# First norm of a two-layer trunk: the weight vector applied per partition while turned blocks leave PSUM

### What is the reference?

```python
def rms_norm(x, g):
    y = x * lax.rsqrt(jnp.mean(x * x, axis=-1, keepdims=True) + NORM_EPS)
    return y * g

for i in range(2):                       # x is 256 tokens x 1024, all float32
    h = rms_norm(x, attn_norm[i])
    c_q, c_kv, k_r, q_d, k_d, v_d, g_mla, g_dil = jnp.split(h @ w_in[i], split_at, axis=-1)
    ...                                  # two attention branches, then SwiGLU (layer 0) or experts (layer 1)
```

### What was edited?

The weight vector is loaded as 8 rows of 128 values, turned once by TensorE into one column for each block k, and applied per partition when a turned block leaves PSUM: ScalarE writes `hi` = weight * block, VectorE writes `lo` = weight * block - `hi`. x comes in three transfers (256, 256 and 512 columns) and is turned block by block, not multiplied before. The order on ScalarE and VectorE is blocks and units in turn, and the squares for the mean stand between units 5, 6 and 7. Slabs 2 and 3 are loaded without their unused columns. The small loads on GpSimd's queue wait for the last block and not for the last product.

```diff
-            sp.dma_start(xs[:, :, 0:CH], xv[:, :, 0:CH]).then_inc(x_in, 16)
-            sp.dma_start(gain[:, 0:CH], attn_norm[0, 0:CH].partition_broadcast(P)).then_inc(gain0_in, 16)
+            sp.dma_start(gain8[:], attn_norm[0].rearrange("(k p) -> k p", p=P)).then_inc(g8_in, 16)
+            sp.dma_start(xs[:, :, 0:256], xv[:, :, 0:256]).then_inc(x_in, 16)
             sp.dma_start(raw[:, 0, 0:2 * LW], stream[0, :, 0:2 * LW]).then_inc(raw0_in, 16)
+            sp.dma_start(xs[:, :, 256:CH], xv[:, :, 256:CH]).then_inc(x0b_in, 16)
             sp.dma_start(raw[:, 0, 2 * LW:4 * LW], stream[0, :, 2 * LW:4 * LW]).then_inc(raw_in[0], 16)
             sp.dma_start(raw[:, 1, 0:4 * LW], stream[1, :, 0:4 * LW]).then_inc(raw_in[1], 16)
             sp.dma_start(xs[:, :, CH:D], xv[:, :, CH:D]).then_inc(x1_in, 16)
-            sp.dma_start(gain[:, CH:D], attn_norm[0, CH:D].partition_broadcast(P)).then_inc(gain1_in, 16)
...
             for s in range(2, RAW):
-                load(s, stream[s])
+                if s < U_V // 2:
+                    sp.dma_start(raw[:, s, 0:4 * LW], stream[s, :, 0:4 * LW]).then_inc(raw_in[s], 16)
+                else:
+                    load(s, stream[s])
...  (GpSimd)
-            g.wait_ge(layers[0].n1.hn, 4)
+            g.wait_ge(x0_lo, KD)
...  (ScalarE)
-                    hT_round(y.n1, 0)
-                    split_to(b + 4, **kw)
-                    hT_round(y.n1, 1)
+                    for k in range(KD):
+                        a.wait_ge(x0_tr, k + 1)
+                        a.activation(hT_hi[:, k, :], ps[:, first_bank(k), 0:S], ACT.Copy, scale=gainT[:, k:k + 1]).then_inc(x0_hi, 1)
+                        split_to(b + (0, 2, 2, 4, 4, 4, 4, 4)[k], **kw)
+                    split_to(b + 6, **kw)
                     square(y.n1, 0)
+                    split_to(b + 7, **kw)
                     square(y.n1, 1)
...  (VectorE)
-                    v.wait_ge(x_in, 16)
-                    v.wait_ge(gain0_in, 16)
-                    x_gain(y.n1, 0)
-                    x_gain(y.n1, 1)
-                    hT_rest(y.n1, 0)
-                    split_to(b + 1, dyn)
-                    v.wait_ge(x1_in, 16)
-                    v.wait_ge(gain1_in, 16)
-                    x_gain(y.n1, 2)
-                    x_gain(y.n1, 3)
-                    split_to(b + 4, dyn)
-                    hT_rest(y.n1, 1)
+                    v.wait_ge(g8_tr, 1)
+                    v.tensor_copy(gainT[:], ps[:, 2, 0:KD]).then_inc(g8_ok, 1)
+                    v.wait_ge(g8_ok, 1)
+                    for k in range(KD):
+                        v.wait_ge(x0_hi, k + 1)
+                        v.scalar_tensor_tensor(out=hT_lo[:, k, :], in0=ps[:, first_bank(k), 0:S], scalar=gainT[:, k:k + 1],
+                                               in1=hT_hi[:, k, :], op0=ALU.mult, op1=ALU.subtract).then_inc(x0_lo, 1)
+                        split_to(b + (0, 2, 2, 4, 4, 4, 4, 4)[k], dyn)
+                    split_to(b + U_V, dyn)
                     mean_square(y.n1)
...  (TensorE)
+                def first_turn(k):
+
+                    pe.wait_ge((x_in, x0b_in, x1_in, x1_in)[k // 2], 16)
+                    if k >= 4:
+                        pe.wait_ge(x0_lo, k - 3)
+                    for t in range(T):
+                        ins = pe.transpose(ps[:, first_bank(k), P * t:P * t + P], xs[:, t, P * k:P * k + P], ident[:])
+                    ins.then_inc(x0_tr, 1)
+
                 if i == 0:
-                    x_turn(y.n1, 0)
+                    pe.wait_ge(g8_in, 16)
+                    pe.transpose(ps[:, 2, 0:KD], gain8[:], ident[0:KD, 0:KD]).then_inc(g8_tr, 1)
+                    pe.wait_ge(g8_ok, 1)
+                    for k in range(2):
+                        first_turn(k)
...
                 for k in range(KD):
-                    if k == 2 + i:
...
-                        x_turn(y.n1, 1)
-                    if k == 4:
-                        pe.wait_ge(y.n1.lo, y.n1.g + 4)
+                    if i == 0:
+                        for kk in {1: (2, 3), 3: range(4, KD)}.get(k, ()):
+                            first_turn(kk)
+                        pe.wait_ge(x0_lo, k + 1)
...
                     wide_unit(b + U_L + k, dyn, hT_hi, hT_lo, LW, k, (2, 4), k == 0, k == KD - 1)
```

More of the change, by code:

```diff
@@ L201, in trunk_kernel @@
         sh = at("sh", [P, T, 16], F32, Mr + 4544)
+        gain8 = at("gain8", [KD, P], F32, Mr + 8192)
+        gainT = at("gainT", [P, KD], F32, Mr + 8704)
         iint = at("iint", [P, P], I32, Mr + 4672)
@@ L273, in trunk_kernel @@
         LO0, US0 = 2 * RAW, RING
-        x_in, x1_in, pos_in, const_ok = sem("x_in"), sem("x1_in"), sem("pos_in"), sem("const_ok")
-        gain0_in, gain1_in, raw0_in = sem("gain0_in"), sem("gain1_in"), sem("raw0_in")
+        x_in, x0b_in, x1_in, pos_in, const_ok = (sem(n) for n in ("x_in", "x0b_in", "x1_in", "pos_in", "const_ok"))
+        g8_in, g8_tr, g8_ok, raw0_in = sem("g8_in"), sem("g8_tr"), sem("g8_ok"), sem("raw0_in")
+        x0_tr, x0_hi, x0_lo = sem("x0_tr"), sem("x0_hi"), sem("x0_lo")
         gain_in, glat_in, p_in, rw_in = sem("gain_in"), sem("glat_in"), sem("p_in"), sem("rw_in")
@@ L380, in hT_groups, with first_bank @@
                     [ps[:, 4 + j, :].rearrange("p (k q) -> p k q", q=P) for j in range(4)])
+        def first_bank(k):
+            return (0, 1, 6, 7)[k % 4]
         def lat_groups(dst):
@@ L461, in _ @@
             g.sem_inc(used, US0)
+            for done_early in (n_hn, n_tr, n_hi, n_lo):
+                g.sem_inc(done_early, 4)
             g.sem_inc(f_xadd, 1)
@@ L1744, in attn @@
                 y, b = layers[i], LBASE[i]
-                if i == 0:
-                    x_turn(y.n1, 0)
+                def first_turn(k):
[5 more added lines that the diff above has]
+                    ins.then_inc(x0_tr, 1)
+                if i == 0:
+                    pe.wait_ge(g8_in, 16)
[3 more added lines that the diff above has]
+                        first_turn(k)
                 else:
                     pe.wait_ge(layers[0].pev_vec, 2)
-                pe.wait_ge(y.n1.lo, y.n1.g + 2)
+                    pe.wait_ge(y.n1.lo, y.n1.g + 2)
                 for k in range(KD):
-                    if k == 2 + i:
-                        if i == 1:
+                    if i == 0:
+                        for kk in {1: (2, 3), 3: range(4, KD)}.get(k, ()):
+                            first_turn(kk)
+                        pe.wait_ge(x0_lo, k + 1)
+                    if i == 1:
+                        if k == 3:
                             pe.wait_ge(layers[0].pev_vec, 4)
-                        x_turn(y.n1, 1)
-                    if k == 4:
-                        pe.wait_ge(y.n1.lo, y.n1.g + 4)
+                            x_turn(y.n1, 1)
+                        if k == 4:
+                            pe.wait_ge(y.n1.lo, y.n1.g + 4)
                     wide_unit(b + U_L + k, dyn, hT_hi, hT_lo, LW, k, (2, 4), k == 0, k == KD - 1)
```

### What did one profiled run look like?

The page is one execution under the profiler, slowest core; times in us unless marked ns, Lnnn a source line. Parts: engine busy times, 40 slices in busy tenths (PEclk is TensorE's granted clock), DMA queues, the critical chain, the costliest instruction groups (busy, mean ns, idle before and its releaser), DMA issues.

```text
span 1857.0 us, 27271 instructions
## 1 busy us (share of the span) xinstructions
PE 1825.9 (98%) x8934; PEld 1525.7 (82%) x8934; DVE 1472.1 (79%) x1689; ACT 1246.2 (67%) x1565; POOL 129.9 (7%) x200
## 2 busy tenths in 40 slices
PE   8999999999999999999999999999999999999996
PEld 7888888888888888887888888888888888888875
DVE  5555776665676556777999999999999999999996
ACT  5555655444456555656778787787888878878874
POOL 1300000000002100001200101001010010010000
PEclk9999999999999999999999999999999999999998
DMA  8543245555546543247999999999999999999981
GB/s 331 209 168 129 92 142 193 184 192 190 184 174 231 204 157 109 99 151 279 382 373 376 390 365 388 380 370 391 368 384 383 368 392 365 388 384 352 419 351 57
DMA packets 74033, 512.57 MB, mean 276 GB/s; under 512 B 8256, under 2 KB 8256, under 8 KB 14064
## 3 DMA queue, kind: packets, MB, share of 16 engines
q1 hardware_dynamic: 69232, 494.76, 69.3%
q0 software_dynamic: 4736, 16.95, 3.2%
HBM read 502.76 MB, written 8.91 MB: 276 GB/s over the span
## 4 chain that ended last, share of the span: by engine, by line
PE 94%; DVE 2%; issue 2%; ACT 1%; POOL 1%; DMA 0%; POOLq 0%; ACTq 0%; DVEq 0%; SPq 0%
PE ps L1694 28%; PE ps L1695 28%; PE ps L1701 28%; PE ps L1870 2%; PE ps L2117 1%; PE ps L1852 1%; PE ps L1827 1%; PE ps L1803 1%; PE ps L1813 1%; PE ps L1712 1%; PE ps L1737 1%; DVE lo L1100 0%; PE ps L1714 0%; PE ps L1718 0%; PE ps L1863 0%
## 5 line engine op out<-in xcount | busy, mean ns | idle before, releaser
L1100 DVE TENSOR_TENSOR lo<-raw,hi 128x1024 fp32r<-128x1024 f32 (+1 forms) x940 | 1100.3, 1211 | 191.7 <-ACT hi L667 189.5
L667 ACT ACTIVATE hi<-raw 128x1024 fp32r<-128x1024 f32 (+1 forms) x940 | 968.8, 1050 | 325.9 <-PE ps L1701 309.2
L1694 PE MATMUL ps<-hi,hs_hi 128*128 128x512 f32 x896 | 356.2, 398 | 0.0
L1695 PE MATMUL ps<-hi,hs_lo 128*128 128x512 f32 x896 | 349.8, 390 | 0.0
L1694 PE MATMUL ps<-hi,hT_hi 128*128 128x512 f32 x768 | 307.2, 400 | 2.5 <-DVE hT_lo L1152 1.1
L1695 PE MATMUL ps<-hi,hT_lo 128*128 128x512 f32 x768 | 300.6, 391 | 0.0
L1701 PE MATMUL ps<-lo,hs_hi 128*128 128x512 f32 x896 | 277.0, 390 | 1.1 <-DVE lo L1100 1.1
L1701 PE MATMUL ps<-lo,hT_hi 128*128 128x512 f32 x768 | 205.8, 390 | 0.0
L1701 PEld LDWEIGHTS ps<-lo,hs_hi 128*128 128x128 f32 x896 | 168.4, 188 | 37.7 <-DVE lo L1100 1.5
L1694 PEld LDWEIGHTS ps<-hi,hs_hi 128*128 128x128 f32 x896 | 168.8, 188 | 33.4
L1695 PEld LDWEIGHTS ps<-hi,hs_lo 128*128 128x128 f32 x896 | 168.9, 189 | 33.2
(11 more groups left out here) (312 smaller groups left out, 1712.4 us busy)
## 6 DMA issues: line engine op xcount, KB each, us to landing
raw<-in_stream SPq DMA_DIRECT2D x468, 1024.0 KB, 5.2
ybuf<-xs POOLq DMA_DIRECT2D x2, 1024.0 KB, 5.5
xs<-in_x SPq DMA_DIRECT2D x2, 512.0 KB, 5.9
gain<-in_ffn_norm POOLq DMA_DIRECT2D x2, 512.0 KB, 7.5
gain<-in_ple_norm POOLq DMA_DIRECT2D x2, 512.0 KB, 6.8
hbuf<-hnf POOLq DMA_DIRECT2D x1, 1024.0 KB, 5.1
xs<-ybuf POOLq DMA_DIRECT2D x1, 1024.0 KB, 12.2
out_x<-hnat SPq DMA_DIRECT2D x4, 256.0 KB, 2.3
```

Source lines behind the costliest of these rows:

```text
L667: a.activation(dst, src, ACT.Copy).then_inc(hi_done, 1)
L1100: v.tensor_tensor(dst, src, h, ALU.subtract).then_inc(lo_done, 1)
L1694: pe.matmul(o, ah, wh[:, kk, :], start=(first and kk == 0), stop=False)
L1695: pe.matmul(o, al, wh[:, kk, :], start=False, stop=False)
```

### How fast was the old version?

| | |
|---|---|
| time, median of 3 runs | 1858.26 us (1857.97 to 1860.01) |
| the profiled execution | 1858.86 us, span 1857.0 us |
| TensorE busy | 1825.9 us, 98% of the span |
| VectorE, ScalarE, GpSimd busy | 1472.1, 1246.2, 129.9 us |
| chain that ended last, by engine | TensorE 94%, VectorE 2%, issue 2%, ScalarE 1%, GpSimd 1% |
| in 0 to 10 us | TensorE busy 1.94 us, DMA 257 GB/s |
| in 10 to 15 us | TensorE busy 4.07 us, DMA 422 GB/s |
| in 15 to 20 us | TensorE busy 5.00 us, DMA 413 GB/s |
| granted TensorE clock in each of these stretches | 1.00 |
| first matmul of the stage after the first projection | 29.61 us |

### What was expected?

TensorE was taken to bound the kernel. An earlier first projection saves 3.9 us if the faster pace follows its first unit, 1.7 us if fixed in time; 3.4 us, carried to the end, gave 1854.9 us, range 1853.0 to 1857.2 us.

### What happened to the run time?

The kernel needs nearly the same time, 0.17% less.

The kernel after takes 1855.96 us, the kernel before in the same comparison 1858.72 us (medians of 21 runs each). The ratio is 0.9983, 95% interval 0.9977 to 0.9989: 3.2 us less (2.0 to 4.3); the two medians alone are 2.8 us apart. One of the 21 executions of the kernel after took 5278.57 us and is a slow one, which the ratio leaves out. The profiled execution took 1854.74 us with a span of 1853.0 us, 4.0 us less span than before.

The account below looks back on a forecast made before the run.

Parts of the forecast that it names:

- within 0.2%: Whole kernel: time after the change within 0.2% of before, chance 0.53; faster by over 0.2% had 0.42, slower 0.05.
- TensorE bounds the kernel, so the gain is carried to the end: Whole kernel: TensorE, busy 98% of the span, has no slack to swallow the likeliest 3.4 us gain.
- First unit near 6.6 us: Start of the first projection: its first unit of matmuls starts near 6.6 us, 4.3 us earlier than before.
- The faster pace 5.4 us after the first unit, at 12.0 us: First projection: matmuls go from 0.28 to 0.153 us each at 12.0 us; stage ends at 25.6 us, 3.9 us saved.
- a pace that comes at a fixed time: First projection, alternative: the faster pace still comes at 16.3 us, so only 1.7 us is saved; no chance given.
- ScalarE's squares and VectorE's subtractions stay ahead of TensorE: First projection: ScalarE's spread squares and VectorE's subtractions were counted to stay ahead of TensorE; no size given.
- The later start of the small loads is not near its use: GpSimd's queue: the small loads start later, but not near the use of what they bring; no size given.
- Likeliest 3.4 us: Whole kernel: 3.4 us saved taken as likeliest, with 3.9 and 1.7 us for the two cases of the faster pace.

### Why was the prediction right?

Forecast were 1854.9 us and a gain of 3.4 us; measured were 1855.96 us and 3.2 us (2.0 to 4.3) by the ratio, 4.0 us by the span of the profiled execution. The outcome lies inside the range, and "within 0.2%" was given the larger chance (0.53); the ratio 0.9983 is there, though its interval reaches past that bound.

**Main cause.** TensorE, busy for 98% of the span, starts its first projection at 7.16 us instead of 10.93 us and leaves it at 25.68 us instead of 29.61 us, and the work at 818 us and at 873 us (the end of layer 1's attention and the start of the experts) stands 3.9 us earlier. 3.77 of the 3.93 us are the earlier first unit. The runs show two parts of it. One is the broadcast loads of the weight vector. In the kernel before, x had landed at 4.4 us, but its multiply waited for such a load until 6.72 us; with only those loads taken out of it the multiply started at 4.60 us and the projection ended 2.16 us earlier. With those loads put back into the kernel after and read by nobody, the first weights landed at 7.75 us and not at 6.22 us, the first unit started at 8.68 us, and 1.74 us of the 3.93 were gone. The rest is, by the traces, the norm's way itself: 4.2 us of multiply, eight transposes and wide evictions stood between the weight vector's landing and the first unit, and they are now two turned blocks of 128 features at a time, scaled while they leave PSUM, done before the first weights have landed. Beginning with a quarter of x instead of a half is a small part of that: with half of x in one load the first unit started 0.35 us later. One part is not settled: the kernel before with only the squares moved and slabs 2 and 3 loaded without their unused columns ended the projection 1.47 us earlier in its trace, while its timed ratio (0.9996, 0.9987 to 1.0006) resolves no gain.

**TensorE bounds the kernel, so the gain is carried to the end.** Right: the shift was 3.9 us at 818 us and at 873 us, and in each of the six variants that were run the shift of the first projection was the same to 0.1 us at 818 us.

**First unit near 6.6 us.** It started at 7.16 us: this step missed by 0.56 us. x landed as forecast (first transpose at 4.27 us, 4.3 us forecast). The forecast let the weights be rounded as soon as ScalarE had finished both blocks, at 5.7 us; ScalarE was free at 5.9 us and idled until they landed, at 6.22 us. Two evictions took 0.90 us, not 0.7. The limit of the start had changed from the norm to the weights, and the landing of the weights was not priced.

**The faster pace 5.4 us after the first unit, at 12.0 us.** The time was right: pairs of 336-column matmuls fell from 0.56 to 0.31 us at 11.7 to 12.2 us. The delay behind the first unit was not: it was 4.8 us to 12.0 us, 0.56 us shorter than forecast. By the forecast's own sum, where the time at the slow pace costs half, that gives back half of the late start, and the last eight transposes took 0.11 us each (0.87 us for all) and not 0.13. That the stage ended at 25.68 us where 25.6 us was forecast is therefore partly luck: small misses that offset each other. The alternative, a pace that comes at a fixed time, fell: with TensorE's idle time filled by six matmuls the first unit ran at the faster pace from 7.11 us, and the stage ended 1.71 us earlier. 0.28 us for 336 columns is the level of 1.2 GHz (336 / 1.2 = 280 ns) and 0.15 us is near that of 2.4 GHz (140 ns); the profile's granted clock reads 1.00 over both, so here the length of a matmul is the better witness.

**ScalarE's squares and VectorE's subtractions stay ahead of TensorE.** Right for the squares, and worth more than the forecast said: TensorE waits for no rounding of ScalarE ahead of units 4 to 7. With the squares put back ahead of unit 4, TensorE idled 2.35 us there, the stage ended 2.55 us later, and the times no longer resolved a gain over the kernel before (ratio 1.0003, 0.9992 to 1.0015). The new order of turning needs the new place of the squares. The subtractions miss by a little; TensorE's weight load ahead of unit 4 waits 0.16 us for one:

```profile
18.21 0.30 PEld L1724 LDWEIGHTS ps<-hi,hT_hi 128*128 128x128 f32 x2 [0.16 <-DVE hT_lo L1223]
```

**The later start of the small loads is not near its use.** Right: GpSimd issues the first two at 18.4 and 19.1 us, and VectorE first uses what they bring at 31.2 us, without a wait for them.

**Likeliest 3.4 us.** It was set between 3.9 us, for a pace that follows the first unit, and 1.7 us, for one at a fixed time. The runs bear out the first, so the trace gives the 3.9; that the ratio gives 3.2 us, close to the 3.4, does not bear out the discount. Its interval holds 3.9 us, and which of the two is nearer the mean gain stays open.

### What carries over to other kernels?

Where one engine is busy from its first instruction to the end, the head of the kernel is paid in full, so count what stands between the first landing and that engine's first useful work, and after a change ask what lands last now. A vector that scales features can be loaded small, turned once and applied per partition where the turned block is evicted anyway: that takes out a broadcast load and a pass together. When work is moved earlier, the small jobs that it used to hide behind must move with it, or the gain comes back as a wait.

### What did the runs show of the hardware?

- How soon TensorE's faster pace comes after its first unit was not one number. The first matmuls at that pace started 5.7 us after it in the kernel before, 4.9 us in the kernel after, 4.1 us in the kernel before with the squares moved and the lighter slabs, and 3.3 us (transposes at 10.80 us) in the kernel after with half of x in one load, with matmuls at 0.28 us each until then. The Trainium skill, "TensorE: Matmul & The Clock Gate", section "What's actually happening", says that the clock gate's watch doesn't start anew with a kernel, so that the point of the rise varies by 500 ns either way. That it varies, these traces show; with 2.4 us between the lowest and the highest they show more, though over kernels whose work ahead of the rise differs, and the measurement decides.
- Six matmuls that nobody reads, in TensorE's idle time ahead of its first unit, brought the faster pace to that unit at 7.11 us, and the stage ended 1.71 us earlier. The ratio to the kernel before was 0.9970 (0.9957 to 0.9983), against 0.9983 (0.9977 to 0.9989) without them; the intervals overlap.
- In the gather at about 847 us, where TensorE first waits 1.6 us, the granted clock falls to the level of one half (0.50 in the kernel after from 850 to 854 us) for a length that differs from trace to trace: a mean of 0.86 or of 0.80 over 845 to 870 us, 1.6 us apart in time.
- A transfer that shares the start of this kernel cost more than its size: a 256 KB broadcast load put ahead of the first weights (a second one was issued behind them) moved their landing from 6.22 to 7.75 us, 1.5 us, though 0.5 us of that is its own issue. The Trainium skill, "DMA: Bandwidth & Descriptors", section "Anatomy of one DMA — SWDGE (gpsimd) path", gives 436 GB/s for the movement of data in loads that GpSimd issues. Taken over to this load, which SyncE issued, moving 256 KB would be an estimated 0.6 us; with the 0.5 us of issue that is 1.1 us, less than the 1.5 us that the trace shows, and the measurement decides.
